# Silu ahead of the next tokens' copy in the experts, a prefetched overflow block, and layer 1's input weights loaded earlier

**Profiler page.** The page is one execution under the profiler, slowest core; times in us unless marked ns, Lnnn a source line. Parts: engine busy times, 40 slices in busy tenths (PEclk is TensorE's granted clock), DMA queues, the critical chain, the costliest instruction groups (busy, mean ns, idle before and its releaser), DMA issues.

```text
span 1762.9 us, 17109 instructions
## 1 busy us (share of the span) xinstructions
PE 1423.4 (81%) x6188; PEld 610.7 (35%) x6188; DVE 353.8 (20%) x825; ACT 324.5 (18%) x613; POOL 346.4 (20%) x436
## 2 busy tenths in 40 slices
PE   3999978998888888888886299698888788888883
PEld 0433355545222222222232245454322323232331
DVE  1101465245000000000000513735100000000001
ACT  2102276311101111011110303631011110111110
POOL 2405154000111111111111234510211111111111
PEclk8999988998989888889998699898999999999996
DMA  9787610157899999999981800109899999999961
GB/s 331 251 326 304 265 67 3 48 221 273 357 419 415 412 404 409 416 419 416 420 366 60 316 0 26 71 25 390 322 417 412 418 417 415 416 412 415 415 263 74
DMA packets 96386, 521.18 MB, mean 296 GB/s; under 512 B 15372, under 2 KB 25864, under 8 KB 40272
## 3 DMA queue, kind: packets, MB, share of 16 engines
q1 hardware_dynamic: 80240, 500.19, 70.1%
q0 software_dynamic: 11904, 17.20, 2.9%
q10 hardware_dynamic: 4192, 3.11, 0.6%
HBM read 520.62 MB, written 21.30 MB: 307 GB/s over the span
## 4 chain that ended last, share of the span: by engine, by line
PE 73%; DVE 9%; ACT 7%; issue 5%; DMA 4%; POOL 1%; ACTq 0%; POOLq 0%; SPq 0%; DVEq 0%
PE ps L824 26%; PE ps L836 17%; PE ps L557 6%; PE ps L554 6%; PE ps L740 4%; PE ps L817 3%; ACT ar L1110 2%; PE ps L508 2%; PE ps L830 2%; DMA wt<-in_ada_w 2%; PE ps L620 2%; DVE ar L1581 2%; DVE ar L1584 2%; PE ps L632 1%; ACT wt L1016 1%
## 5 line engine op out<-in xcount | busy, mean ns | idle before, releaser
L824 PE MATMUL ps<-wt,ar 128*64 128x512 f32 x1408 | 311.7, 595 | 1.4 <-ACT ar L1104 1.4
L836 PE MATMUL ps<-wt,ar 128*64 128x512 f32 x704 | 206.4, 741 | 26.0 <-DVE ar L1584 26.0
L1580 DVE TENSOR_TENSOR ar<-ar,ps 64x256 f32<-64x256 f32 x65 | 27.5, 423 | 892.5 <-ACT ar L1110 892.5
L824 PEld LDWEIGHTS ps<-wt,ar 128*64 128x64 f32 x1408 | 106.5, 138 | 198.3 <-issue 196.5
L1751 POOL COPY idsc<-ids 128x1 uint32 (+1 forms) x64 | 11.7, 183 | 739.0 <-ACT ar L1107 739.0
L824 PE MATMUL ps<-ar 128*64 128x512 f32 x672 | 149.6, 598 | 0.8 <-ACT ar L1104 0.8
L830 PE MATMUL ps<-cf,ar 128*128 128x128 f32 x130 | 33.9, 345 | 143.3 <-DVE ar L1581 143.3
L1104 ACT ACTIVATE ar<-ps 128x512 f32<-128x512 f32 x65 | 38.8, 597 | 471.7 <-PE ps L817 471.7
L557 PE MATMUL ps<-ar,wt 128*128 128x512 f32 (+1 forms) x320 | 119.5, 531 | 2.4 <-DVE ar L1211 2.4
L1107 ACT ACTIVATE ar<-ps 128x512 f32<-128x512 f32 x65 | 38.8, 597 | 441.6 <-PE ps L836 441.6
L836 PEld LDWEIGHTS ps<-wt,ar 128*64 128x64 f32 x704 | 59.5, 166 | 143.5 <-issue 126.3
(11 more groups left out here) (277 smaller groups left out, 1353.6 us busy)
## 6 DMA issues: line engine op xcount, KB each, us to landing
wt<-in_expert_w_gate SPq DMA_DIRECT2D x44, 2048.0 KB, 11.6
wt<-in_expert_w_up SPq DMA_DIRECT2D x44, 2048.0 KB, 16.4
wt<-in_expert_w_down SPq DMA_DIRECT2D x44, 2048.0 KB, 14.1
wt<-in_ada_w SPq DMA_DIRECT2D x42, 1024.0 KB, 7.0
ar<-in_expert_w_gate SPq DMA_DIRECT2D x21, 2048.0 KB, 11.2
ar<-in_expert_w_up SPq DMA_DIRECT2D x21, 2048.0 KB, 16.4
ar<-in_expert_w_down SPq DMA_DIRECT2D x21, 2048.0 KB, 13.7
wt<-in_w_in SPq DMA_DIRECT2D x10, 1024.0 KB, 16.7
```

What stands on the lines that cost most here:

```text
L824: ins = mm(ps[64 * u:64 * u + 64, q, :], hs[:, q, k % 4, 64 * (k // 4):64 * (k // 4) + 64], w[:, u * 4096 + k * 512:u * 4096 + (k + 1) * 5 ...
L836: ins = mm(ps[64 * u:64 * u + 64, 4 + q, :], hidT[:, 2 * (j % 2) + j // 2, :], w[:, j * D + u * 512:j * D + (u + 1) * 512], start=(j == 0) ...
```

**Timings so far.**

| what | value |
|---|---|
| median of 3 runs (lowest to highest) | 1769.88 us (1761.9 to 1772.01) |
| the profiled execution, and its span | 1764.8 us, 1762.9 us |
| PE busy | 1423.4 us, 81% |
| chain that ended last: PE, DVE, ACT, DMA | 73%, 9%, 7%, 4% |
| queue q1, share of 16 DMA engines | 70.1% of the span |
| gate, up, down weights, issue to landing | 11.6, 16.4, 14.1 us (median) |
| expert 31's down weights issued, layer 0 and 1 | at 897.35 and 1692.61 us |
| its down product starts, layer 0 and 1 | at 937.31 and 1732.66 us |
| its gate-up starts, layer 0 and 1 | at 927.84 and 1723.19 us |
| first combine of layer 0 starts (ScalarE) | at 974.94 us |

**Computes.**

```python
hid = jax.nn.silu(xb @ w_gate[e]) * (xb @ w_up[e])   # 1024 -> 512
return hid @ w_down[e]                                # 512 -> 1024
...
y = hier_moe(jnp.concatenate([h2, h2c], axis=0), *moe_args)
x = x + g2 * y[:B_ * L].reshape(B_, L, D_MODEL)
ctx = ctx + cg2 * y[B_ * L:].reshape(B_, C, D_MODEL)
# next layer: h @ w_in[l], hc @ w_in[l]
```

**Patch.** In the loop over experts, ScalarE does the silu of expert e first and the copy of the rows of expert e+1 behind it. The first overflow block's rows are gathered during expert 31 as if they were those of a 33rd expert, transposed on PE in expert 31, and copied, in both layers; the first overflow block then starts at its gate-up. Layer 1's `w_in` loads are issued once expert 31's down product of layer 0 is done, ahead of the loads of `y_d`, on the same queue.

```diff
@@ sync
-                for i in range(6):
-                    load_win(l, i)
                 if l == 0:
+                    for i in range(6):
+                        load_win(l, i)
...
                 sp.wait_ge(s_dn.h, s_dn.at(l, E))
+                if l == 0:
+                    for i in range(6):
+                        load_win(1, i)
                 sp.wait_ge(s_ov[l], 11 * n_ov + 1)
@@ tensor
-                def expert(i, r, last=False):
+                def expert(i, r):
...
                     gate_up(q, place(w)[0], s_gu.h)
-                    if not last:
-
-                        pe.wait_ge(s_xg[1 - q].h, s_xg[1 - q].at(l, 48 * i + 16 * ((r + 1) // 2 + 1)))
-                        gather_T(1 - q, xg[:, 1 - q], s_gt.h)
+                    pe.wait_ge(s_xg[1 - q].h, s_xg[1 - q].at(l, 48 * i + 16 * ((r + 1) // 2 + 1)))
+                    gather_T(1 - q, xg[:, 1 - q], s_gt.h)
...
-                pe.wait_ge(s_y.h, s_y.at(l, E))
+                pe.wait_ge(s_y.h, s_y.at(l, E - 1))
+                pe.wait_ge(s_gtc.h, s_gtc.at(l, E + 1))
...
-                with pe.Fori(0, NOV[l]) as j:
+                with pe.Fori(0, 1) as j:
                     with pe.If(j < n_ov):
-                        pe.wait_ge(s_ovx[l], 16 * j + 16)
+                        pe.wait_ge(s_ovw[l], 48)
+                        gate_up(0, place(2)[0], s_ov[l])
+                        pe.wait_ge(s_ov[l], 5)
+                        hid_T(s_ov[l])
+                        pe.wait_ge(s_ov[l], 7)
+                        down(0, place(2)[1], s_ov[l])
+                with pe.Fori(1, NOV[l]) as j:
...
@@ scalar
-                    if not last:
-                        act.wait_ge(s_gt.h, s_gt.at(l, e + 2))
-                        if type(i) is not int or i > 0 or q:
-                            act.wait_ge(s_gu.h, s_gu.at(l, e))
-                        evac_hs(1 - q, s_gtc.h)
                     act.wait_ge(s_gu.h, s_gu.at(l, e + 1))
                     if type(i) is not int or i > 0 or q:
                         act.wait_ge(s_hid.h, s_hid.at(l, e))
                     silu(q, s_sil.h)
+                    if not last:
+                        act.wait_ge(s_gt.h, s_gt.at(l, e + 2))
+                        evac_hs(1 - q, s_gtc.h)
@@ gpsimd
-                    if not last:
+                    if not last or q == 0:
...
-                with g.Fori(0, NOV[l]) as j:
+                with g.Fori(0, 1) as j:
+                    with g.If(j < n_ov):
+                        G.tensor_copy(idsc[:, 0:1], ids[:, E:E + 1]).then_inc(s_ov[l], 1)
+                        g.wait_ge(s_ov[l], 9)
+                        g.sem_inc(s_go, 1)
+                        scatter_dma(0, s_ovs[l])
...
```

More of the change, by code:

```diff
@@ L304, in backbone @@
         s_ovi = layered("s_ovi", 1)
-        s_gi = layered("s_gi", 32)
+        s_gi = layered("s_gi", 33)
         s_si = layered("s_si", 32)
-        s_gt = layered("s_gt", 32)
-        s_gtc = layered("s_gtc", 32)
+        s_gt = layered("s_gt", 33)
+        s_gtc = layered("s_gtc", 33)
         s_gu = layered("s_gu", 32)
@@ L321, in backbone @@
         s_wdn = [layered(f"s_wdn{w}", 16 * n) for w, n in enumerate((11, 11, 10))]
-        s_xg = [layered(f"s_xg{q}", 256) for q in range(2)]
+        s_xg = [layered(f"s_xg{q}", 272 - 16 * q) for q in range(2)]
         s_scat = [layered(f"s_scat{q}", 256) for q in range(2)]
@@ L865, in _ @@
                 expert(E // 6, 0)
-                expert(E // 6, 1, last=True)
-                pe.wait_ge(s_y.h, s_y.at(l, E))
+                expert(E // 6, 1)
+                pe.wait_ge(s_y.h, s_y.at(l, E - 1))
+                pe.wait_ge(s_gtc.h, s_gtc.at(l, E + 1))
                 pe.wait_ge(s_ovi.h, s_ovi.at(l, 1))
                 n_ov = pe.value_load(ovi[0:1, 0:1], min_val=0, max_val=NOV[l])
-                with pe.Fori(0, NOV[l]) as j:
+                with pe.Fori(0, 1) as j:
                     with pe.If(j < n_ov):
-                        pe.wait_ge(s_ovx[l], 16 * j + 16)
+                        pe.wait_ge(s_ovw[l], 48)
[5 more added lines that the diff above has]
+                with pe.Fori(1, NOV[l]) as j:
+                    with pe.If(j < n_ov):
+                        pe.wait_ge(s_ovx[l], 16 * j)
                         gather_T(0, xg[:, 0], s_ov[l])
@@ L1135, in _ @@
                 expert(E // 2 - 1, 0, False)
-                expert(E // 2 - 1, 1, True)
+                expert(E // 2 - 1, 1, False)
                 act.wait_ge(s_scat[0].h, s_scat[0].at(l, 16 * E // 2))
                 n_ov = act.value_load(ovi[0:1, 0:1], min_val=0, max_val=NOV[l])
-                with act.Fori(0, NOV[l]) as j:
+                with act.Fori(0, 1) as j:
+                    with act.If(j < n_ov):
+                        act.wait_ge(s_ov[l], 3)
+                        silu(0, s_ov[l])
+                        act.wait_ge(s_ov[l], 8)
+                        evac_y(0, s_ov[l])
+                with act.Fori(1, NOV[l]) as j:
                     with act.If(j < n_ov):
@@ L1604, in _ @@
                 n_ov = v.value_load(ovi[0:1, 0:1], min_val=0, max_val=NOV[l])
-                with v.Fori(0, NOV[l]) as j:
+                with v.Fori(0, 1) as j:
+                    with v.If(j < n_ov):
+                        v.wait_ge(s_ov[l], 4)
+                        hidden(0, s_ov[l])
+                        v.wait_ge(s_ov[l], 6)
+                        evac_hT(s_ov[l])
+                with v.Fori(1, NOV[l]) as j:
                     with v.If(j < n_ov):
@@ L1784, in _ @@
                 n_ov = g.value_load(ovi[0:1, 0:1], min_val=0, max_val=NOV[l])
-                with g.Fori(0, NOV[l]) as j:
+                with g.Fori(0, 1) as j:
[4 more added lines that the diff above has]
+                        scatter_dma(0, s_ovs[l])
+                        g.wait_ge(s_ovs[l], 16)
+                        G.tensor_tensor(junk[:], epsc[:], epsc[:], ALU.mult).then_inc(s_ov[l], 3)
+                with g.Fori(1, NOV[l]) as j:
                     with g.If(j < n_ov):
```

**Effect.** Run time went down by 2.8%.

| | before | changed |
|---|---|---|
| median | 1770.95 us (4 runs, 1761.9 to 1787.2) | 1723.42 us (4 runs, 1716.33 to 1728.39) |
| ratio, 95% interval | | 0.9719 (0.964 to 0.9798) |
| profiled execution, its span | 1764.8 us, 1762.9 us | 1724.41 us, 1722.6 us |
| up weights, issue to landing (page) | 16.4 us | 34.2 us |

The change made the kernel 47.5 us faster, against a forecast of 49.

The account below looks back on a forecast made before the run. The prediction took the full DMA engines as the floor, so only the weights' lead could be won: 26 and 23, about 49 us off 1769.9, near 1721 us, 8 times in 10 between 1702 and 1742.

Parts of the forecast that it names:

- The weights' transfer as the floor: Experts: DMA engines, already full at share 1.01 and 415 GB/s, set the floor; only the weights' lead can be won.
- The sizes by layer: Experts end earlier: layer 0 near 916 in place of 941.0, 25 us; layer 1 about 1713 in place of 1736.3, 23 us.
- The sum: End of layer 0: first combine near 949 in place of 974.94, 26 us earlier, hardly more than the experts gave.
- What the chain alone is worth: Experts' chain with the silu first: 1.34 us per expert, 86 us for all 64, if nothing else held them.
- The overflow block: Between down products: 24.1 us becomes near 15 without gather, transposes and copy, held by its own weights; gain mostly handed back.
- The earlier input weights: Layer boundary: some 24 us of transfer from near 922 keeps combined outputs from landing before 949; next projection never waited for them.
- The way to the other side: Experts: new weight waits lower PE's clock and use up 1.34 us; outputs' loads queue some 10 us: 1780 us.

**Why the prediction was right, and which steps of it were off.**

**Main cause.** ScalarE copied the next expert's rows, and waited for their transposes, ahead of the silu, 1.34 us in the chain of every expert. With that order alone turned round, the kernel took 1720.59 us against 1763.8; the whole change took 1723.42 against 1770.95. What kept the gain at 47.5 us is the transfer of the weights: with a third of it left out, the same change was worth 110 us. That this order was the gain is the step on which the forecast rested, and it held.

**The weights' transfer as the floor: held.** The forecast did not book the 86 us that 64 chains are worth, but only the lead of some 26 us that the weights had over their use in each layer. After the change PE waited 63.9 us for up weights in 37 of 64 experts, each up transfer took 34.2 us from issue to landing in place of 16.4, and the DMA engines moved 420 GB/s. With a third of the weight traffic left out (half of the up and of the down weights not loaded from each layer's fourth expert on, so that the output is another), the kernel before stayed at 1763.9 us and the changed one fell to 1653.9. So PE's chain had set the pace before, with the engines full beside it, and the engines set it now. The forecast had the last expert of layer 0 find its up weights near 903 us and end its down product near 916; they released its gate-up at 904.82, and the product ended at 918.2. The Trainium skill, "DMA: Bandwidth & Descriptors", section "Where 436 GB/s comes from", puts the ceiling of the path into on-chip memory at 435 GB/s; the 420 measured here lie under it.

**The sizes by layer: too large by a few microseconds.** Forecast were 25 and 23 us for the experts of the two layers; the traces have 19.8 and 20.1. The sum had taken 26 us for layer 0, up to the first combine (974.94 to 949); that came at 954.66, 20.3 earlier. With 3.0 us ahead of the experts, which no part of the change explains, and 2.8 lost between the layers, the profiled pair differs by 40.3 us, and the medians by 47.5. The kernel before scatters from 1754.4 to 1787.2 us, so that the forecast of 49 met the median more closely than its terms deserve: that closeness is in part luck.

**What the chain alone is worth: sized too small.** 86 us was the 1.34 us times 64. With a third of the weight traffic left out the change gave 110 (1763.9 to 1653.9). The step that was missing is the clock: the forecast named it only as a danger (waits lowering it), and it moved the other way. Before, PE stood idle for 2.2 us ahead of the hidden transpose, and the down product behind it took 5.35 us or more in place of 3.65 in 35 of 65 blocks, with a granted clock of 0.89 to 0.95, a mix of the 1.2 and 2.4 GHz levels. After, that idle time was 0.9 us, the product took the longer time in 12 of 65 blocks, and the clock was 0.96. That it is this idle time was shown by filling it with two unused products in the kernel before with a third of its weight traffic left out: no wait was shortened, the clock stood at 1.00 where it had been 0.89, the down products took 239.2 us in place of 308.4, and the time fell from 1763.9 to 1696.9 us (one run each, on two chips; the 69 us of the down products are read from the traces and do not hang on the comparison of totals). The Trainium skill, "TensorE: Matmul & The Clock Gate", section "Part 1: The HAM clock gate (the "warmup" mystery)", says that the throttled state is the default and "activity releases the throttle"; these runs agree, 0.89 without the filler and 1.00 with it.

**The overflow block: missed.** The forecast gave it near 15 us with its rows prefetched, from the end of one down product to the end of the next; it took 23.1 (918.2 to 941.3) where it had taken 24.1. The 15 is 24.1 less the 9.0 us that lay ahead of its gate-up. The forecast named its weights as what would hold it, but its 15 leaves nothing for their wait. The rows lay ready, and gate-up waited 7.5 us for the block's weights, because one wait covers gate, up and down weights; then it ran for 9.4 us, where it had taken 8.9. Before, the last of these weights were issued at 914.72 us, landed in 18.1 us, and were wanted only at 949.97; now they were issued at 892.01 us, landed in 33.6, and were wanted at 918.2. The up weights, issued at 889.15 us, had landed in 26.3, near 915.5.

**The earlier input weights: right that they bring nothing, wrong in how.** The forecast had the outputs' read queue behind them on their queue. But they had all been issued at 942 us, and the read was issued only at 949. From the read's issue to the first combine it took 5.6 us, and 5.5 with the input weights put back behind the read. What they delayed was the overflow block's scatter, which ended 5.01 us after its instruction, and 1.44 us after it with the input weights put back. The first combine came at 954.66 us, not at 949. With the input weights put back the stretch between the layers was 58.8 us in place of 62.3; the total, 1724.09 us, cannot show so little.

**The way to the other side: a part of it came.** The 1780 us that the forecast held possible needed new waits for weights that lower PE's clock and use up the 1.34 us. The waits came, 0.3 to 2.8 us each, and behind eight of the 37 gate-up took 8.6 to 8.8 us in place of 7.1; all gate-up products together took 477.0 us in place of 461.3. But the down products took 257.6 us in place of 301.8, since a larger gap had been closed, and the clock rose from 0.91 to 0.96 in the stretch from 600 to 880 us.

**What to carry to other kernels.**

Full DMA engines do not say what sets the pace: look for the wait. In the kernel before no product of the experts waited for a weight load, and the up weights landed in 16 us, about 26 us ahead of their use at the end of a layer. A shorter chain could cash just that lead and no more. When two pieces of work for one engine come ready together, put first the one that the other engines wait for; and count a gap on PE not by its own length alone but by what the product behind it takes at the lower clock. A prefetch of one input is worth next to nothing, 1.1 us here, while another input of the same block, here its weights, comes later.

**What the runs showed of the hardware that was not expected.**

- Idle time of 2.2 us, with 0.5 us more ahead of the down product, in a cycle of 14.4 to 16.1 us, was enough to lower TensorE's clock: 37 of 65 down products took over 5 us in place of 3.65. With 0.9 us in place of 2.2 it was 17 of 65, and with the 2.2 us filled by unused products 1 of 65. The filling took 69 us off the down products, more than the reordering of the chain gave the kernel with its full weights.
- Once its loads landed some 34 us after their issue, SyncE's issues of 2 MB loads mostly took about 5 us each in place of 0.4, as here in the changed kernel:

```profile
542.76 0.42 SPq L383 DMA_DIRECT2D wt<-in_expert_w_up  x1
...
604.95 5.34 SPq L387 DMA_DIRECT2D ar<-in_expert_w_down  x1
```

- A scatter of 128 half rows ended 1.44 us after its instruction with the DMA engines all but idle (12 GB/s), and 5.01 us after it beside a stream of weights (297 GB/s).
- The same weights moved at 413 to 415 GB/s in the kernel before, where a load landed 11 to 16 us after its issue, and at 419 to 420 in the changed kernel, where it took 28 to 34 us.
